# Norms over 1024 channels of a streaming encoder step: statistics per token on partitions, three columns wide, and spread back by small matmuls

## The diff under test

The sums of squares (and in the LayerNorm of values) are computed with the data as the weights of the matmul, in three pieces of 91, 91 and 90 tokens (`TOKENS`), and a shifted window of a 0/1 row (`sel`) as the moving matrix, so that the sum of a token lands on a partition, in one of three columns. Variance, root and reciprocal work on 91x3. Three matmuls (`spread`), whose weights are one column broadcast to 128 and whose moving matrix is a unit matrix, then write the value of each token to all 128 partitions of a bank of 272. The LayerNorm's mean is spread in the same way. Some of these steps are in another place of their engine's order than the old ones, and the last norm's result of each block is copied to SBUF by ScalarE for GpSimd and part of VectorE's tiles. The norms over 256 and 512 channels stay as they were.

The diff, cut to its core:

```diff
+TOKENS = ((0, 91), (91, 91), (182, 90))
+ROWS = TOKENS[0][1]
+SELS = 2 * len(TOKENS)
...
-YMEAN, YSQ = (7, 4), (0, 1)
+YSUMS = (7, 5)
+YMEAN = (4, 7)
...
+        def one_at(c, n):
+
+            return sel[:, SELS - 1 - c:SELS - 1 - c + n]
+
+        def ymean(b):
+            return ps[:, YMEAN[b], 0:HB]
...
-            def sqrt_of(n, b=None):
-
-                s = slice(0, T) if b is None else blk(b)
+            def sqrt_of(n):
+
                 act.wait_ge(var_done, n + 1)
-                nc.scalar.activation(var_b[:, s], var_b[:, s], ACT.Sqrt).then_inc(sqrt_done, 1)
+                nc.scalar.activation(var_b[:], var_b[:], ACT.Sqrt).then_inc(sqrt_done, 1)
+
+            def token_sqrt(n):
+
+                act.wait_ge(var_done, n + 1)
+                nc.scalar.activation(tvar[0:ROWS, n, :], tvar[0:ROWS, n, :], ACT.Sqrt).then_inc(sqrt_done, 1)
...
-            def mean_square(b):
-
-                act.wait_ge(ymean_done, b + 1)
-                nc.scalar.activation(rstd_b[:, blk(b)], ps[:, YMEAN[b], 0:HB], ACT.Square, scale=1.0 / D).then_inc(msq_done, 1)
-
-            mean_square(0)
             hi(act, U_AO + KD - 1)
             evac_z(KD - 1)
-            mean_square(1)
...
+            def rstd_copy(b):
+
+                act.wait_ge(frstd_put, b + 1)
+                nc.scalar.activation(rstd_b[:, blk(b)], ps[:, 4 + b, 0:HB], ACT.Copy).then_inc(rstd_copied, 1)
...
                 evac_f(n)
                 if n == 12:
-                    sqrt_of(N_F, 0)
-            sqrt_of(N_F + 1, 1)
+                    token_sqrt(N_F)
+                if n == 13:
+                    rstd_copy(0)
+            token_sqrt(N_F + 1)
+            rstd_copy(1)
...
+            nc.vector.memset(sel[:], 0.0).then_inc(const_set, 1)
+            dve.wait_ge(const_set, 2)
+            nc.vector.memset(sel[:, SELS - 1:SELS], 1.0).then_inc(const_set, 1)
...
-            def variance(n, src, count, b=None):
-
-                s = slice(0, T) if b is None else blk(b)
-                dst = var_b[:, s] if b is not None else two(var_b[:])
-                nc.vector.tensor_scalar(dst, src, 1.0 / count, EPS, ALU.mult, ALU.add).then_inc(var_done, 1)
+            def variance(n, src, count):
+
+                nc.vector.tensor_scalar(two(var_b[:]), src, 1.0 / count, EPS, ALU.mult, ALU.add).then_inc(var_done, 1)
+
+            def token_variance(n, bank):
+
+                nc.vector.tensor_scalar(tvar[0:ROWS, n, :], ps[0:ROWS, bank, 0:len(TOKENS)], 1.0 / D, EPS,
+                                        ALU.mult, ALU.add).then_inc(var_done, 1)
...
-            def inverse(n, dst=None, b=None):
-                s = slice(0, T) if b is None else blk(b)
+            def inverse(n):
                 dve.wait_ge(sqrt_done, n + 1)
-                nc.vector.reciprocal(dst[:, s] if dst is not None else stat(n), var_b[:, s]).then_inc(rstd_done, 1)
+                nc.vector.reciprocal(rstd_b[:], var_b[:]).then_inc(rstd_done, 1)
                 dve.wait_ge(rstd_done, n + 1)
+
+            def token_inverse(n):
+                dve.wait_ge(sqrt_done, n + 1)
+                nc.vector.reciprocal(trstd[0:ROWS, n, :], tvar[0:ROWS, n, :]).then_inc(rstd_done, 1)
...
-            variance(N_IN, ps[:, 4, 0:HB], D, 0)
-            inverse(N_IN, None, 0)
+            token_variance(N_IN, 4)
+            token_inverse(N_IN)
 
             def u_split(n):
                 b, k = divmod(n, KD)
...
             dve.wait_ge(vecs_in, 16)
             for n in range(2 * KD):
                 b, k = divmod(n, KD)
-                if n == 5:
+                if n == 4:
                     dve.wait_ge(xstat_done, 2)
-                    variance(N_IN + 1, ps[:, 5, 0:HB], D, 1)
-                if n == KD:
-                    inverse(N_IN + 1, None, 1)
+                    token_variance(N_IN + 1, 5)
+                if n == 6:
+                    token_inverse(N_IN + 1)
+                if k == 0:
+                    dve.wait_ge(xrstd_put, b + 1)
...
-                sums = ps[:, YSQ[b], 0:HB]
-                dve.wait_ge(msq_done, b + 1)
+                w = len(TOKENS)
+                sums, squares = ps[0:ROWS, YSUMS[b], 0:w], ps[0:ROWS, YSUMS[b], w:2 * w]
+                mean, square, var = tmean[0:ROWS, b, :], tsquare[0:ROWS, b, :], tvar[0:ROWS, N_LN + b, :]
                 dve.wait_ge(ystat_done, b + 1)
-                n = link(nc.vector.scalar_tensor_tensor(out=sums, in0=sums, scalar=1.0 / D, in1=rstd_b[:, blk(b)],
+                nc.vector.tensor_scalar(mean, sums, -1.0 / D, None, ALU.mult).then_inc(tmean_done, 1)
+                dve.wait_ge(tmean_done, b + 1)
+                n = link(nc.vector.tensor_tensor(square, mean, mean, ALU.mult))
+                dve.wait_ge(dve_self, n)
+                n = link(nc.vector.scalar_tensor_tensor(out=var, in0=squares, scalar=1.0 / D, in1=square,
                                                         op0=ALU.mult, op1=ALU.subtract))
                 dve.wait_ge(dve_self, n)
-                nc.vector.tensor_scalar(sums, sums, 0.0, EPS, ALU.max, ALU.add).then_inc(var_done, 1)
+                nc.vector.tensor_scalar(var, var, 0.0, EPS, ALU.max, ALU.add).then_inc(var_done, 1)
 
             def centre(n):
                 b, k = divmod(n, KD)
-                return link(nc.vector.scalar_tensor_tensor(out=y[:, k, blk(b)], in0=ps[:, YMEAN[b], 0:HB], scalar=-1.0 / D,
-                                                           in1=y[:, k, blk(b)], op0=ALU.mult, op1=ALU.add))
+                dve.wait_ge(ymean_put, b + 1)
+                return link(nc.vector.tensor_tensor(y[:, k, blk(b)], ymean(b), y[:, k, blk(b)], ALU.add))
 
             def gate(n):
                 b, k = divmod(n, KD)
...
 
             moments(0)
             moments(1)
-            inverse(N_LN, None, 0)
+            token_inverse(N_LN)
             centred = centre(0)
             for n in range(2 * KD):
                 b, k = divmod(n, KD)
                 following = centre(n + 1) if n + 1 < 2 * KD else 0
+                if n == 0:
+                    token_inverse(N_LN + 1)
                 if n == KD:
-                    dve.wait_ge(ln_norm, KD)
-                    inverse(N_LN + 1, None, 1)
+                    gate(n - 1)
+                if k == 0:
+                    dve.wait_ge(yrstd_put, b + 1)
                 dve.wait_ge(dve_self, centred)
                 nc.vector.tensor_tensor(y[:, k, blk(b)], y[:, k, blk(b)], stat(N_LN + b), ALU.mult).then_inc(ln_norm, 1)
                 centred = following
-                if n >= 1:
+                if n >= 1 and n != KD:
...
-                variance(N_F + b, ps[:, 4 + b, 0:HB], D, b)
-                inverse(N_F + b, rstd_b, b)
-
-
+                token_variance(N_F + b, 4 + b)
+                token_inverse(N_F + b)
+                if b:
+                    dve.wait_ge(frstd_put, NB + 1)
                 dve.wait_ge(f_evac, F_EVACS)
                 tiles = FINAL_DVE[b]
 
                 def scale(i, b=b, tiles=tiles):
 
                     m = tiles[i]
-                    rstd = rstd_b[:, blk(b)]
+                    rstd = ps[:, 4, 0:HB] if b and m < 4 else rstd_b[:, blk(b)]
+                    if m >= 4 or not b:
+                        dve.wait_ge(rstd_copied, b + 1)
...
-            def sums(bank, src, k, done=None):
-
-                ins = nc.tensor.matmul(ps[:, bank, 0:HB], ones[:], src, start=k == 0, stop=k == KD - 1)
-                if done is not None:
-                    ins.then_inc(done, 1)
-
-            pe.wait_ge(const_set, 1)
+            def token_sums(bank, c, width, src, first, last):
+
+                for i, (at, n) in enumerate(TOKENS):
+                    ins = nc.tensor.matmul(ps[0:n, bank, c:c + width], src[:, at:at + n], one_at(i, width),
+                                           start=first and i == 0, stop=last and i == len(TOKENS) - 1)
+                return ins
+
+            def spread(dst, columns):
+
+                for i, (at, n) in enumerate(TOKENS):
+                    ins = nc.tensor.matmul(dst[:, at:at + n], columns[0:n, i:i + 1].to_broadcast([n, P]), eye[0:n, 0:n],
+                                           start=True, stop=True)
+                return ins
+
+            def rstd_spread(n, bank, done):
+
+                pe.wait_ge(rstd_done, n + 1)
+                spread(ps[:, bank, 0:HB], trstd[:, n, :]).then_inc(done, 1)
+
+            pe.wait_ge(const_set, 3)
 
             def xstat(b):
                 pe.wait_ge(xsum1_done if b else xsum_done, 4)
-                nc.tensor.matmul(ps[:, 4 + b, 0:HB], ones[:], y[:, 0, blk(b)], start=True, stop=True).then_inc(xstat_done, 1)
+                token_sums(4 + b, 0, len(TOKENS), y[:, 0, blk(b)], True, True).then_inc(xstat_done, 1)
 
             xstat(0)
+            pe.wait_ge(pool_set, 2)
+            rstd_spread(N_IN, 4, xrstd_put)
 
             def last_taps():
 
...
                                 ready(pe, k)
                                 if k == 2:
```

(111 more changed lines are left out.)

15 lines of the change are left out of this document (9 added, 6 removed).

## The computation

```python
def rmsnorm(x, g):
    y = x * lax.rsqrt(jnp.mean(x * x, axis=-1, keepdims=True) + NORM_EPS)
    return y * g

def layernorm(x, g, b):
    mu = jnp.mean(x, axis=-1, keepdims=True)
    xc = x - mu
    y = xc * lax.rsqrt(jnp.mean(xc * xc, axis=-1, keepdims=True) + NORM_EPS)
    return y * g + b

h = x
u = rmsnorm(h, g_pre[0])                        # N_IN
a, gl, z = split(u @ w_in, 3)                   # 3 x 1024 columns
v = a * sigmoid(gl)
y = depthwise_conv(v, width=31) + b_dw
y = silu(layernorm(y, g_ln, b_ln))              # N_LN
out = (y * silu(z)) @ w_a_out
h = h + rmsnorm(out, g_post[0])                 # N_O
lat = rmsnorm(h, g_kv_in) @ w_kv_a              # N_H, shared with the next line
p = rmsnorm(h, g_pre[1]) @ w_b_in
...                                             # norms over 256 and 512 channels, attention
h = h + rmsnorm(out, g_post[1])                 # N_F, the output
```

## Baseline

| what | value |
|---|---|
| time, median of 3 runs | 595.87 us (595.82 to 596.9) |
| span of the profiled execution | 595.9 us |
| mean granted TensorE clock | 0.979 |
| TensorE matmuls busy | 540.7 us, 91% |
| VectorE busy | 425.6 us, 71% |
| ScalarE busy | 305.3 us, 51% |
| GpSimd busy | 304.1 us, 51% |
| chain that ended last | TensorE 56%, VectorE 22%, GpSimd 7%, issue 7%, ScalarE 4% |

### Profiler output for the unedited kernel

One profiled execution on the slowest core, in us unless ns is written; L12 is line 12 of the kernel. 1 busy time (PEld: TensorE's weight loads), 2 busy tenths in 40 slices (PEclk: granted clock), 3 DMA queues, 4 the chain that ended last, 5 costly groups with the idle time before them and its releaser, 6 DMA issues.

```text
span 595.9 us, 10872 instructions
## 1 busy us (share of the span) xinstructions
PE 540.7 (91%) x4060; PEld 494.8 (83%) x4060; DVE 425.6 (71%) x837; ACT 305.3 (51%) x732; POOL 304.1 (51%) x281
## 2 busy tenths in 40 slices
PE   0899999999896799889999998899999999899992
PEld 0899999999856799888999997687778778579992
DVE  4889998999998967897578021756876877873144
ACT  6766265385476874655335325355445355537220
POOL 4778778898899750774629731101300301416034
PEclk9899999999999799999999999999999999999997
DMA  7423223223305310350224232030030040121003
GB/s 253 127 71 109 76 74 96 83 56 94 91 1 145 118 52 2 105 149 11 55 88 125 87 88 60 6 86 19 2 91 19 0 127 20 53 54 54 1 30 122
DMA packets 31397, 43.17 MB, mean 72 GB/s; under 512 B 5840, under 2 KB 21744, under 8 KB 31344
## 3 DMA queue, kind: packets, MB, share of 16 engines
q1 hardware_dynamic: 31344, 42.47, 24.3%
HBM read 37.25 MB, written 3.10 MB: 68 GB/s over the span
## 4 chain that ended last, share of the span: by engine, by line
PE 56%; DVE 22%; POOL 7%; issue 7%; ACT 4%; SPq 3%; DMA 2%; POOLq 0%; DVEq 0%; ACTq 0%
PE ps L462 14%; PE ps L464 13%; PE ps L463 13%; DVE ps L1029 8%; POOL part L1386 4%; PE ps L1754 4%; PE ps L1795 3%; PE ps L1775 3%; ACT probs L866 1%; DVE probs L1280 1%; POOL rtop_lo L453 1%; DVE ps L956 1%; POOL rlow_lo L453 1%; DVE rowmax L1253 1%; SPq L518 1%
## 5 line engine op out<-in xcount | busy, mean ns | idle before, releaser
L453 POOL TENSOR_TENSOR rlow_lo<-stage,rlow_hi 128x384 fp32r<-128x384 f32 (+2 forms) x88 | 97.8, 1128 | 194.8 <-ACT rlow_hi L447 194.7
L462 PE MATMUL ps<-act_hi,rlow_hi 128*128 128x272 f32 (+1 forms) x368 | 110.1, 299 | 14.1 <-issue 6.6
L1029 DVE SCALAR_TENSOR_TENSOR ps<-v,vecs,ps 128x574 f32<-128x574 f32 x162 | 118.3, 812 | 0.0
L462 PE MATMUL ps<-act_hi,rtop_hi 128*128 128x272 f32 x384 | 111.9, 291 | 3.0 <-DVE v L1000 1.7
L464 PE MATMUL ps<-act_hi,rtop_lo 128*128 128x272 f32 x384 | 111.1, 289 | 0.0
L463 PE MATMUL ps<-act_lo,rtop_hi 128*128 128x272 f32 x384 | 110.5, 288 | 0.0
L464 PE MATMUL ps<-act_hi,rlow_lo 128*128 128x272 f32 (+1 forms) x368 | 108.3, 294 | 0.0
L463 PE MATMUL ps<-act_lo,rlow_hi 128*128 128x272 f32 (+1 forms) x368 | 108.2, 294 | 0.0
L462 PEld LDWEIGHTS ps<-act_hi,rlow_hi 128*128 128x128 f32 (+1 forms) x368 | 70.7, 192 | 16.4 <-issue 8.8
L462 PEld LDWEIGHTS ps<-act_hi,rtop_hi 128*128 128x128 f32 x384 | 72.2, 188 | 4.0 <-POOL rtop_lo L453 2.0
L453 POOL TENSOR_TENSOR rtop_lo<-stage,rtop_hi 128x384 fp32r<-128x384 f32 (+1 forms) x56 | 64.1, 1169 | 22.1 <-ACT rtop_hi L447 22.1
(11 more groups left out here) (191 smaller groups left out, 1223.6 us busy)
## 6 DMA issues: line engine op xcount, KB each, us to landing
stage<-w_in SPq DMA_DIRECT2D x64, 192.0 KB, 2.6
stage<-w_bi SPq DMA_DIRECT2D x24, 256.0 KB, 2.7
stage<-w_ao SPq DMA_DIRECT2D x16, 256.0 KB, 3.1
stage<-w_bo SPq DMA_DIRECT2D x16, 256.0 KB, 2.7
stage<-w_qb SPq DMA_DIRECT2D x16, 192.0 KB, 2.6
xT<-x_t SPq DMA_DIRECT2D x4, 544.0 KB, 5.4
y_out<-xT SPq DMA_DIRECT2D x16, 136.0 KB, 1.8
stage<-w_kb SPq DMA_DIRECT2D x8, 256.0 KB, 2.6
```

The lines of the kernel that those rows point to most:

```text
L453: nc.gpsimd.tensor_tensor(l, stage[:, u % STAGES, 0:unit_cols(u)], h.bitcast(F32), ALU.subtract).then_inc(lo_done, 1)
L462: nc.tensor.matmul(out, wh, xh, start=start, stop=False)
L1029: ins = nc.vector.scalar_tensor_tensor(out=dst, in0=src, scalar=tap, in1=dst, op0=ALU.mult, op1=ALU.add)
```

## Expected

The prediction took TensorE to bound the kernel over most of its span (91% busy). Its terms, -1.0 - 1.2 - 0.8 + 0.3 + 0.4 = -2.3, and -0.7 for the clock, gave 592.9 us, range 589.5 to 597.0.

## On the chip

The edit cost 1.3% of the run time.

| kernel | median | runs | ratio to the kernel before, 95% interval |
|---|---|---|---|
| before | 596.38 us (595.82 to 597.32) | 4 | |
| changed | 604.35 us (603.8 to 605.43) | 4 | 1.0134 [1.0115, 1.0153] |
| changed, a second session | 605.18 us (604.93 to 605.56) beside 596.78 | 4 | 1.0143 [1.0123, 1.0164] |

The change makes the kernel 8 us slower. The profiled execution of the changed kernel took 603.8 us, of which 602.0 lie between its first and last instruction. The executions of the kernel before in the later sessions have the same 1.7 to 1.8 us outside that span, and spans from 593.7 to 596.4; the trace shown of it (595.9) is one of the long ones, so the traces differ by 6.1 us where the medians differ by 8.0.

The account below looks back on a forecast made before the run.

Parts of the forecast that it names:

- 0.8 us saved: LayerNorm behind the convolution: the 1.85 us reciprocal turns into spreads, saving 0.8 of the 6.57 us TensorE stands still.
- 0.7 more by the clock: Behind the LayerNorm: a shorter gap may spare some of the low clock, counted as -0.7 us.
- 0.15 to 0.2 each: LayerNorm: price in us of each of 18 small sum matmuls and nine spreading ones, set beside a transpose's 0.22.
- the sums end at about the old time: LayerNorm: the 18 small sum matmuls, then nine spreading ones, behind the last tap result end about when the old ones did.
- lies behind TensorE's own work: LayerNorm: the second reciprocal is hidden behind TensorE's own work; no separate saving given.
- forecast +0.3: Out-projection and K/V stretch: four added spreads, against shrinking waits for VectorE's folds, together cost 0.3 us.
- the credit: Out-projection and K/V stretch: the 2.9 us of waits for VectorE's folds should shrink, offsetting the added spreads.
- forecast -1.2: Start: the 1.78 us reciprocal before the second block starts earlier, but a spread stands behind weight 7; about 1.2 us saved.
- forecast -1.0: End: the last norm's chain of about 3.6 us falls to 2.6, saving 1.0 us.
- 0.6 us less for end and last stage together: End and last stage: 1.0 us saved on the final chain, against 0.4 added by the last stage's spread and sums.
- forecast 0.4: Last stage, ahead of the end: its spread and sums add 0.4 us.
- The rival that was named: Small matmuls' loads don't overlap, 0.3 us each, and formerly hidden norms hold TensorE in order: about 599 us; slower's chance 0.11.

## Review

### Why the prediction was wrong

The forecast was 592.9 us, and the kernel takes 604.4, against 596.4 before. The largest causes are two, of 3 to 3.5 us each: the LayerNorm behind the convolution, and the spreads that the residual and K/V norms put on a full TensorE. With three repairs of order and clock together (four unused wide matmuls ahead of the LayerNorm's sums, its second spread three tiles earlier, one K/V spread half a product later) the new form took 600.8 us, still 4 more than the kernel before.

**The LayerNorm (forecast: 0.8 us saved, and 0.7 more by the clock; measured: with it alone new the kernel is 0.53% or 3.2 us slower).** The step that failed is the price "0.15 to 0.2 each" for the small matmuls and the sentence that the sums end at about the old time. The price holds at 2.4 GHz: three small sums take 0.51 us there. But the granted clock fell to 1.2 GHz 0.8 us into the sums, three then take 0.92, and three spreads 1.32. So the 18 sums behind the wait took 4.85 us (4.16 in a second trace) instead of the 3.47 of the seven wide ones. Behind them two of VectorE's 91x3 operations took 0.83 and 1.00 us instead of 0.16 and 0.17, while GpSimd ran a subtraction; the forecast has no term for that. The fall of the clock was tested by itself: in the idle stretch of the kernel before, 36 small sums let it fall as idling does, and 12 wide sums held it at 1.00. And the loss was undone: with four wide, useless matmuls ahead of the sums the 18 sums took 2.90 us, the VectorE operations 0.16 again, and the kernel 1.6 to 1.8 us less (1.0117 [1.0094, 1.0141] against 1.0143 [1.0123, 1.0164]; the intervals overlap). The forecast that a shorter gap would spare some of the low clock was wrong twice: the gap filled with small matmuls had the low clock earlier, and holding the clock in the kernel before gained nothing (0.9992), since the tiles weren't ready.

**Its second spread (forecast: "lies behind TensorE's own work").** True of the old reciprocal, which VectorE ran by itself in 1.85 us. Its replacement is a TensorE instruction, and stands behind what TensorE has to do: VectorE waited 3.75 us for it, ScalarE's split of block 0's last tile stood behind that wait in ScalarE's order, and TensorE itself ran dry for 1.18 us. Moved three tiles ahead, the wait vanished and the kernel took 2.3 to 2.8 us less.

**The residual and K/V norms (forecast +0.3, measured +3.4 us with them alone new, 1.0057).** Two terms failed. The spreads were priced too low, at 0.4 to 0.5 us each where each took 0.67 to 0.69; four are 2.7 us instead of 1.6 to 2.0. And the credit was too large: the waits for VectorE's folds shrank by only 0.7 us of the 2.9, while new waits for reciprocals came in, 1.5 us in all and 1.2 of them for one. In the traces this stretch is 2.9 us longer, and 4.4 where a further stretch of low clock falls behind the last wait for folds. With each of the four spreads done twice the kernel took 0.5 to 1.3 us more, and 2.0 in the trace. Putting the spread with the 1.2 us wait half a product later gave 1.1 to 1.5 us back.

**The start (forecast -1.2, measured +0.9 us with the first norm alone new, 1.0015 [1.0000, 1.0029]).** What failed is that the new order would bring the result earlier. In the trace block 1's first product starts at 25.17 instead of 24.43 us: the spread stands behind weight 7 and the products of tile 7 and runs at 23.43, when the old reciprocal was through at 23.4 as well.

**The end (forecast -1.0, measured -1.1 in the trace).** The total held, its working didn't: the terms as the forecast lists them (0.5 for the sums, three times 0.2, 0.5 for a spread, 0.4 or 0.5 for a copy or a second spread) add to 2.0 to 2.1 us, not to the 2.6 that it writes. Measured are 2.75, from the last sums to GpSimd's start, against 3.63 before, so the hit owes something to luck. With the last norm alone new the kernel's time was unchanged, 1.0003 [0.9990, 1.0016]. The forecast of 0.6 us less for end and last stage together lies just at the edge of that; how much the sums and the spread ahead of the end cost (forecast 0.4), no run shows by itself.

**The rival that was named** came nearest: loads that don't overlap, 0.3 us a matmul, and TensorE held in its own order, about 599 us. The 0.3 is what was measured in the LayerNorm (0.92 for three), for the reason of the clock, and the holding is what experiments undid. It was given a chance of 0.11. The small matmuls had been priced from transposes in the attention, at 391.67 us, where the granted clock was 1.00.

The Trainium skill, page "TensorE: Matmul & The Clock Gate", section "LDWEIGHTS (loading the stationary operand)", gives a weight load's time as its columns over 1.2 GHz, whatever its number of rows; for two loads of 91 columns, which is what the two records of a float32 sum suggest, that would be an estimate of 0.15 us. The trace agrees at the high clock (0.17) and has 0.31 at the low one. The same page, section "What's actually happening", says that the clock is set by how busy TensorE has lately been. It doesn't say what counts as busy. Who takes the busy time of the profile for it would expect no fall in the sums, where that is 4.00 of 4.00 us; the trace shows a clock of 0.55 there, and the measurement decides.

**What stays open.** How the LayerNorm's loss divides between the low clock itself and VectorE's two long operations behind it: every run that removed one removed the other too. And how the residual and K/V norms' 3.4 us divide. Six of the eleven traces with these norms new have a further stretch of low clock between 268 and 284 us, behind a wait of 1.3 us for folds; where nothing else was altered in the stretch, it is 1.5 us longer by it (0.84 and 0.74 from 272 to 280 with them alone new; 1.00 in one trace of the changed kernel, 0.85 and 0.72 from 276 to 284 in the other). The small sums aren't needed for it. With the old norms there the clock falls as well, somewhat earlier, in four of eight traces (0.64 from 268 to 272 with the last norm alone new, 0.65 with the 12 wide matmuls); in these two the stretch is only 0.2 us longer, since the wait of 1.3 us for the folds behind it shrinks to 0.2. Why the low clock comes in some executions and not in others, and whether the new norms move it behind that wait, was not tested. A wide matmul at that place, or a spread in another number format, was not tried.

### What to carry to other kernels

Cutting a 272-wide operation to three columns makes it cheaper on VectorE (a reciprocal by nine tenths, from 1.85 to 0.17 us) and moves the wait to TensorE, where the result must be spread again; on a kernel that TensorE binds, count each spread at its full time and ask where it stands in TensorE's order. Price small matmuls at both clock levels (0.17 and 0.31 us for a sum here), and look what stands ahead of them: behind a wait the clock fell in a run of them as in an idle stretch, though the profile calls it busy. Look too at what the small operations behind them will run beside. And an idle stretch with a low clock behind it may cost nothing; test that before counting on it.

### What the hardware showed that was not expected

- With 36 small float32 matmuls back to back (91 weight columns, 6 streamed) the granted clock fell from 1.00 to 0.50 as with an idle TensorE; 12 wide ones (272 streamed) in the same place held it at 1.00.
- With four wide matmuls ahead of them 18 small ones took 2.90 us, against 4.85 and 4.16 in two traces without. The wide ones took 1.8 us, most of it in a wait of 1.2; they put the small ones back by 0.5 us.
- With a single 128-column float32 matmul ahead of each three small ones the clock fell all the same: 0.85 from 188 to 192 us, 0.50 from there to 204.
- VectorE operations on 91x3 with all operands in SBUF took up to 1.25 us instead of 0.16 beside a GpSimd subtraction of 128x512, and in the changed kernel ended with it within 0.02 us.
- A reciprocal on 91x3 took 0.17 us and on 128x272 1.85; a root on ScalarE 0.20 against 0.43.
